# Router products dealt between w_o products, and part of a gather moved ahead of a transpose

## The edit

The router products of tiles 0 and 2 are issued in steps of two k, with w_o products of tile 1 between the steps; `wo_second(1, (4,))` goes ahead of the mask products; two of the eight column blocks of the first gather for tiles 0 and 2 are issued ahead of the last transposes of tile 1; and these transposes go through another PSUM bank (7 in place of 6), as bank 6 now holds the gather. `first_part` takes a list of blocks. `logits_step` opens and closes its accumulation groups in another way, with the tiles in reverse order at the last k.

```diff
             def r_turn(t, half):
                 for k in range(4 * half, 4 * half + 4):
-                    last = tr(bank[5 + half][:, 128 * (k % 4):128 * (k % 4) + 128], h3[:, t, 128 * k:128 * k + 128])
+                    last = tr(bank[5 + half * (1 + t)][:, 128 * (k % 4):128 * (k % 4) + 128],
+                              h3[:, t, 128 * k:128 * k + 128])
                 last.then_inc(ht_ps, 1)
...
+            def logits_step(ks, *tiles):
+                for k in ks:
+                    for t, out in reversed(tiles) if k == KT - 1 else tiles:
+                        m = 128 if t < 2 else NS
+                        last = mm(out[0:m, :], hT[:, k, 128 * t:128 * t + m], wr[:, k, :],
+                                  start=(k == 0 and t == tiles[0][0]), stop=(k == KT - 1 and t == tiles[0][0]))
+                return last
+
+            def first_part(blocks, tiles):
+                for b, kk in blocks:
+                    for t in tiles:
+                        last = mm(bank[6 + b][:, 128 * kk:128 * kk + 128],
+                                  h3[:, t, 128 * (4 * b + kk):128 * (4 * b + kk) + 128], Ssl[:, t, 0:128],
+                                  start=(t == 0 and kk == 0), stop=(t == 1 and kk == 3))
+                return last
...
             pe.wait_ge(ht_sb, 3)
-            logits(0, bank[6][:, 72:108])
-            logits(2, bank[6][:, 108:144]).then_inc(lg_ps, 1)
+            early = ((0, bank[6][:, 72:108]), (2, bank[6][:, 108:144]))
+            logits_step((0, 1), *early)
             wo_second(1, (3,)).then_inc(wo_half, 1)
-            wo_second(0, (4, 5, 7, 6)).then_inc(wo_ps, 1)
-            wo_second(1, (7,))
+            logits_step((2, 3), *early)
+            wo_second(0, (4,))
+            logits_step((4, 5), *early)
+            wo_second(0, (5,))
+            logits_step((6, 7), *early).then_inc(lg_ps, 1)
+            wo_second(0, (7, 6)).then_inc(wo_ps, 1)
+            wo_second(1, (7, 4))
             mask = rt[:, 0:96]
             pe.wait_ge(mask_ready, 1)
...
             pe.wait_ge(r_ready, 3)
             r_turn(1, 0)
-            wo_second(1, (4, 5, 6)).then_inc(wo_ps, 1)
+            wo_second(1, (5, 6)).then_inc(wo_ps, 1)
+            pe.wait_ge(first_s, 1)
+            pe.wait_ge(hp_ready, 2)
+            first_part(((0, 0), (0, 1)), (0, 2))
             pe.wait_ge(r_ready, 4)
             r_turn(1, 1)
-
+            late = (1, bank[5][:, 0:36])
             pe.wait_ge(ht_sb, 4)
-            logits(1, bank[5][:, 0:36], 0, 4)
+            logits_step(range(4), late)
             pe.wait_ge(ht_sb, 5)
-            logits(1, bank[5][:, 0:36], 4, KT).then_inc(lg_ps, 1)
-            pe.wait_ge(first_s, 1)
-            pe.wait_ge(hp_ready, 2)
...
-            for b in range(2):
-                first_part(b, range(4), (0, 2))
+            logits_step(range(4, KT), late).then_inc(lg_ps, 1)
+            first_part(((0, 2), (0, 3), (1, 0), (1, 1), (1, 2), (1, 3)), (0, 2))
             pe.wait_ge(mask_ready, 2)
...
             for b in range(2):
-                first_part(b, range(4), (1,)).then_inc(first_ps, 1)
+                first_part([(b, kk) for kk in range(4)], (1,)).then_inc(first_ps, 1)
```

ScalarE's copy of the turned rows reads the same bank as the transposes write:

```diff
-                                   bank[5 + half][:, :].rearrange("p (k n) -> p k n", k=4), ACT.Copy).then_inc(ht_sb, 1)
+                                   bank[5 + half * (1 + t)][:, :].rearrange("p (k n) -> p k n", k=4), ACT.Copy)\
+                        .then_inc(ht_sb, 1)
```

## The program it belongs to

```python
m = gated sum of three branches, each projected to D_MODEL
h = layernorm(ALPHA * x + m @ w_o, ln1_g, ln1_b)
...
lg = h @ w_group + b_group                    # 4 columns
gsel = argmax(lg); gw = softmax(lg)[gsel]
le = (h @ w_expert + b_expert) of group gsel  # 32 columns, 8 per group
top_p, top_i = top_k(softmax(le), 2)
y = sum over experts e of gate[:, e] * (silu(h @ w_up[e][:, :256]) * (h @ w_up[e][:, 256:])) @ w_down[e]
out = layernorm(ALPHA * h + y, ln2_g, ln2_b)
```

## The kernel as it stood

| what | value |
|---|---|
| median of 3 runs | 571.51 us (568.72 to 575.42) |
| the profiled execution, its own time | 572.18 us |
| its span | 570.3 us |
| TensorE busy (matmul) | 532.7 us, 93% |
| VectorE busy | 265.3 us, 47% |
| DMA share of the core's 16 engines, 352 to 357 us | 1.01 |
| the same, 357 to 361 us | 0.90 |
| the same, 361 to 371 us | 0.74 |
| the same, 371 to 385 us and 385 to 447 us | 1.02 and 1.01 |
| the same, 447 to 483 us and 508 to 543 us | 1.00 and 1.01 |
| two pieces of the chain that ended last | DMA into the ring from w_up, 35.02 us from 447.70; from w_down, 33.77 us from 508.69 |

### Its profile

The page is one execution under the profiler, slowest core; times in us unless marked ns, Lnnn a source line. Parts: engine busy times, 40 slices in busy tenths (PEclk is TensorE's granted clock), DMA queues, the critical chain, the costliest instruction groups (busy, mean ns, idle before and its releaser), DMA issues.

```text
span 570.3 us, 9537 instructions
## 1 busy us (share of the span) xinstructions
PE 532.7 (93%) x3939; PEld 322.2 (56%) x3939; DVE 265.3 (47%) x790; ACT 107.6 (19%) x253; POOL 48.9 (9%) x64
## 2 busy tenths in 40 slices
PE   8999999998999999999999999999999598988794
PEld 4555555474577777887776557545655152532232
DVE  1182653799789986874652686511012000100016
ACT  1001112011333524432000321111111010120013
POOL 0000000001021346320000000000000000200000
PEclk9999999999999999999999978999999798899988
DMA  8990442954293668844989937799999999999972
GB/s 288 404 347 14 148 149 56 367 172 151 74 318 114 191 197 285 262 142 161 366 331 411 321 105 309 289 434 418 428 422 428 423 428 421 431 416 422 407 269 79
DMA packets 48626, 162.47 MB, mean 285 GB/s; under 512 B 6306, under 2 KB 25724, under 8 KB 39364
## 3 DMA queue, kind: packets, MB, share of 16 engines
q1 hardware_dynamic: 39760, 138.76, 63.0%
q0 software_dynamic: 3728, 14.33, 7.2%
q10 hardware_dynamic: 5092, 8.74, 4.5%
HBM read 159.02 MB, written 2.77 MB: 284 GB/s over the span
## 4 chain that ended last, share of the span: by engine, by line
PE 65%; DMA 13%; DVE 13%; ACTq 5%; issue 2%; ACT 1%; SPq 1%; POOLq 0%; POOL 0%; DVEq 0%
PE bank L659 14%; PE bank L838 13%; PE bank L1215 7%; DMA ring<-in_w_up 6%; DMA ring<-in_w_down 6%; PE bank L602 5%; PE bank L1360 3%; PE bank L1245 3%; PE bank L1185 3%; ACTq L1663 2%; ACTq L1664 2%; PE bank L1167 2%; PE bank L1049 2%; DVE ring L1888 2%; DVE gates L2021 2%
## 5 line engine op out<-in xcount | busy, mean ns | idle before, releaser
L659 PE MATMUL bank<-ring,work 128*128 128x512 f32 (+2 forms) x224 | 94.0, 555 | 0.9 <-DVE work L1902 0.9
L838 PE MATMUL bank<-work,ring 128*128 128x264 f32 x384 | 90.1, 390 | 0.0
L838 PEld LDWEIGHTS bank<-work,ring 128*128 128x128 f32 x384 | 71.5, 190 | 14.3 <-issue 2.5
L1215 PE MATMUL bank<-ring,work 128*32 128x512 f32 x304 | 58.6, 645 | 3.5 <-DMA proj<-in_w_up 1.8
L659 PEld LDWEIGHTS bank<-ring,work 128*128 128x128 f32 x224 | 40.1, 193 | 29.7 <-issue 25.1
L2548 DVE SCALAR_TENSOR_TENSOR work<-work,bank 128x256 f32<-128x256 f32 x8 | 3.4, 421 | 88.0 <-ACT work L1724 88.0
L1215 PE MATMUL bank<-proj,work 128*32 128x512 f32 x96 | 38.5, 629 | 6.0 <-DMA ring<-in_w_up 6.0
L2560 DVE COPY gates<-bank 128x512 f32<-128x512 f32 x7 | 4.8, 692 | 62.3 <-PE bank L1360 53.6
L981 PE MATMUL bank<-work,ring 128*128 128x264 f32 x128 | 31.5, 392 | 0.8 <-ACT gates L1569 0.6
L1215 PEld LDWEIGHTS bank<-ring,work 128*32 128x32 f32 x304 | 15.6, 118 | 27.0 <-issue 26.8
L981 PEld LDWEIGHTS bank<-work,ring 128*128 128x128 f32 x128 | 23.5, 190 | 8.8 <-issue 3.7
(11 more groups left out here) (364 smaller groups left out, 809.2 us busy)
## 6 DMA issues: line engine op xcount, KB each, us to landing
ring<-in_w_up SPq DMA_DIRECT2D x19, 2048.0 KB, 22.3
ring<-in_w_in SPq DMA_DIRECT2D x21, 1024.0 KB, 6.6
ring<-in_w_down SPq DMA_DIRECT2D x8, 2048.0 KB, 22.4
proj<-in_w_up SPq DMA_DIRECT2D x5, 2048.0 KB, 23.1
extra<-in_w_up SPq DMA_DIRECT2D x4, 2048.0 KB, 27.1
proj<-in_w_down SPq DMA_DIRECT2D x3, 2048.0 KB, 28.9
ring<-in_w_o SPq DMA_DIRECT2D x4, 1024.0 KB, 10.2
misc<-in_w_up SPq DMA_DIRECT2D x3, 1024.0 KB, 22.4
```

What stands on the lines that cost most here:

```text
L659: last = mm(bank[2 * (i % 2) + t][:, 0:w], lhs[:, k, 128 * t:128 * t + 128], rhs[:, k % 4, :], start=(k == 0), stop=(k == KT - 1))
L838: last = mm(b[:, 0:TOK], w[:, k, 128 * (n % 2):128 * (n % 2) + 128], xT[:, k, 0:TOK], start=(k == 0), stop=(k == KT - 1))
L1215: last = mm(bank[5][32 * j:32 * j + 32, :], xTe[q // 2 % 2][:, k, s0:s0 + CAP], up_at(q, j, k), start=(k == 0), stop=(k == KT - 1))
```

## On the chip

Run time went up by 0.83%.

The changed kernel took 576.57 us (median of 11 runs, 575.86 to 579.0), the kernel before 572.94 us (11 runs, 568.72 to 575.42). The ratio is 1.0083, with a 95% interval of 1.0061 to 1.0104: slower by some 4.7 us between the means (577.2 and 572.5), by 3.6 us between the medians. Of the executions traced for this study one was a slow one, that of the kernel with the dealing alone (582.01 us, against that kernel's median of 575.98), so no difference rests on its time.

The account below looks back on a forecast made before the run. The prediction took the TensorE-VectorE chain from 333 to 361 us, then a nearly full weight stream, as the bound. Gains of 0.5 + 0.5, about 1 us of 571.5, gave 570.4 us, range 567.5 to 573.2.

Parts of the forecast that it names:

- a gain of about 1 us in this stage: From 333 to 361 us, where TensorE and VectorE alternate on one chain: 0.5 + 0.5, about 1 us of 571.5.
- The clock is kept up by wide passes between the narrow ones, worth up to 1.8 us.: In the router stage: the 12 wide w_o passes after the narrow ones give back at most 12 x 0.15 = 1.8 us.
- The last router product ends 2.5 us later, and one w_o product ahead of the mask products wins that back.: Router to mask: mask near 345, mask products wait; a 0.9 us w_o product compensates, so w_o ends about 0.5 us earlier.
- The moved gather gains 0.5 us.: Behind the last logits: up to 1.3 us off the gather, of which only VectorE's 0.54 us wait for second places counts.
- What the stage gains or loses comes out of the end one for one.: Behind the stage, the weight stream starts when routing ends and is full almost to the end; gains carry through nearly whole.
- The other side, "the clock falls all the same, the result comes 4 us later, about 573 us.": Router stage: first result 4 us later rather than 2.5; mask, residual and transposes slip 1.5 us or more.

## Afterwards

### Why the prediction was wrong

The prediction was 570.4 us, within 1% of before, from a gain of about 1 us in this stage. The changed kernel was 0.83% slower (1.0061 to 1.0104), at 576.57 us, outside the range of 567.5 to 573.2. It stayed within 1% of before, to which the prediction gave 0.93, but as a loss and not as the gain that was its reason.

**The main cause.** The dealing, that is, w_o products of tile 1 placed between the router products of tiles 0 and 2, made the loss. It puts three w_o products ahead of the router's result, and VectorE's routing, some 5.1 us from that result to the mask, waits for it; the mask in turn holds up everything behind. With the w_o products dealt, but the router products tile after tile, the kernel was still 0.69% slower than before (1.0046 to 1.0092); with the router products in one block, tile after tile, the result signalled behind it, and all else of the change in place, it was not slower (0.9986, 0.9960 to 1.0012). The difference is 0.83%, or 4.7 us, and that is the size of the whole loss: this is shown. (The dealing as the change has it, with the moved gather back in its place, cost 0.57%, 1.0024 to 1.0091.)

Two executions in which the clock stayed at 1.00 up to the mask show the path: undealt (only the gather part moved), VectorE read the result 2.70 us after the first router product and the mask products came at 7.83; dealt tile after tile it was 5.65 and 10.78, so 2.95 us later each. TensorE then sat idle for 1.61 us until the mask was there, its clock fell right behind, and four wide passes took 3.51 us in place of about 1.9. Together, less what the w_o product taken ahead won, that is 3.83 us at the first issue of a weight transfer into a buffer freed by the experts' products (28.97 and 32.80). These executions took 567.46 and 572.11 us, 4.65 apart; their kernels' medians are 571.68 and 576.42, so an execution at either median was not traced.

Two limits: with the router products in one block, tiles in turn, moving the result's signal alone from behind three w_o products to ahead of them took 1.7 us off (1.0066 and 1.0037, intervals that overlap), so the wait for the result is shown by the traces and not by a time of its own; and the clock need not fall behind such an idle time, as with that signal held it stayed at 1.00 behind 1.81 us.

**A likely second cost, which the prediction had not seen.** The change also takes tiles 0 and 2 in turn at each k. In a block, that order, with the start and stop flags that go with it, made the 32 router passes 5.74 us long (4.13 tile after tile) and the kernel 0.0051 slower (1.0037, 1.0002 to 1.0072, and 0.9986, 0.9960 to 1.0012: the intervals overlap a little). At full clock the first eight passes took 1.11 us in turn in the changed kernel and 1.08 for tile 0 alone in the kernel dealt tile after tile; there eight later ones of tile 0 took 0.98 and eight of tile 2, with 8 columns of weights, 0.43. Four of each in turn would by these give 0.70; later eights in turn took 0.97, in the execution of 582.01 us of the dealing alone, whose wide passes were no slower (1.12 us a pair, 1.10 to 1.12 there). On top of the dealing this costs less: 1.0083 against 1.0069, which the intervals do not tell apart.

Step by step:

- *"The clock is kept up by wide passes between the narrow ones, worth up to 1.8 us."* Wrong, and in the changed kernel's trace the opposite: 0.50 for some 13 us, 2.08 us for a pair of wide passes. But the dealing alone doesn't decide it: the clock fell in the router part of one of three dealt executions that were traced, and in four of five undealt ones. The prediction took a low clock seen in one execution as a property of the order of products. How often it falls in each kernel is not known from so few.
- *"The last router product ends 2.5 us later, and one w_o product ahead of the mask products wins that back."* This is the step that failed. The result came 7 us later (11.01 in place of 4.09), and 2.95 us later between the two executions at full clock. The mask products came 5.14 us later (16.14 in place of 11.00), and the w_o product taken ahead won back only 0.69 us of that: from the mask products to tile 1's last transposes 4.31 us in place of 5.00. It fills TensorE's time, while the chain runs through VectorE. Of its 2.5 us the prediction charged only some 0.6, as the mask in the kernel before was done 1.85 us ahead of the mask products (9.15 and 11.00). But that slack was there only because the clock had fallen; with the router products undealt at full clock it is 0.06 us (7.77 and 7.83). The sum thus took the low clock's slack and the full clock's gain together.
- *"The moved gather gains 0.5 us."* The gain is larger and is given back. From tile 1's last transposes to its gather it is 8.75 to 8.77 us in all six traced kernels that have the move, 9.75 before, in part at a low clock; but with it TensorE runs out of work ahead of that gather (idle 1.10 and 0.95 us in the changed kernel; before only 0.78, just ahead of it), and the gather itself then runs at a low clock: 2.89 to 3.75 us in all six, 2.02 in the two without the move. Moved alone it was neutral (0.9992, 0.9955 to 1.0030).
- *"What the stage gains or loses comes out of the end one for one."* Right: from the first freed buffer to the end it was 204.7 to 205.6 us in the seven traced executions of 567 to 577 us, and 207.2 in that of 582.01 us.
- *The other side, "the clock falls all the same, the result comes 4 us later, about 573 us."* The mechanism was the right one and its size too small: in the profiled execution the result came 6.92 us later, and from the first router product to the first freed buffer 6.24 us were lost (31.37 and 37.61).

The Trainium skill, page "TensorE: Matmul & The Clock Gate", section "Part 1: The HAM clock gate", gives the clock two levels, 1.2 and 2.4 GHz. The traces agree: stretches at 0.50 and at 1.00. Of the rise at a kernel's start the same section says that its moment varies from run to run of one kernel. The traces show that in the middle of a kernel the fall varies too: the same block of router passes ran at 1.00 throughout in one execution (2.59 us) and fell to 0.50 in another (3.97 us). So a clock read in one trace was no ground to give the change credit for it.

What stays open: how much of the low clock of the changed kernel's profiled execution (0.75 mean from the first router product to the end of the first expert up-projection, 0.85 before) is the change's doing and how much that execution's, and so how much of the 4.7 us is the wait for the result and how much the clock; and why passes with tiles in turn are slower, and whether the order or the flags make them so. None of these was tried.

### What to carry to other kernels

When narrow products feed a chain on another engine, let them go first and signal them at once; deal other work in behind the signal, not ahead of it, unless the chain has slack to spare (dealt ahead 1.0069, behind 0.9986 here). Before a clock that fell in one trace enters the sum, look whether slack elsewhere exists only because of it, and price the chain at full clock as well. And a product moved into an idle time is gone from where it came from: check what that later place then waits for.

### What the runs showed of the hardware that was not expected

- In the changed kernel the clock stood at half while TensorE was busy by the records for 2.00 of every 2.00 us, with narrow passes and wide ones mixed, for some 13 us; it came back only in a run of wide passes alone. The same order of these products kept 1.00 in an execution of another kernel, that with the gather part put back. Shortly ahead of the router products TensorE had been idle for 1.30 us; there was such an idle time in all eight executions, 1.05 to 1.48 us in the five in which the clock then fell and 1.13 to 1.17 in the three that kept it, so its length does not tell them apart.
- Router passes with weights of 128 columns and of 8 columns in turn took about as long as if all had 128 (at full clock 1.11 us for the first eight, 1.08 for the first eight of tile 0 alone; later ones 0.97 and 0.98), though eight 8-column ones by themselves took 0.43.
